# Products with the sample states moved into the projection stream of a two-layer hybrid decoder step

## The chip, the cores and the metric

The kernel runs on one core of a Trainium2 chip. The metric is the device time of one execution in microseconds (us). Its engines here are TensorE (PE, with its weight loads shown as PEld), VectorE (DVE), ScalarE (ACT), GpSimd (POOL) and SyncE (SP). Each has its own queue and takes its instructions in order; they wait for each other on semaphores.

## What is computed

One step of a decoder trunk with two layers: 256 prompt tokens of one sequence, and one new token for each of 8 samples, 264 columns in all. Each layer is RMSNorm, one input projection, a mixer of two parallel groups, one output projection, RMSNorm, and a channel mixer (a dense SwiGLU in layer 0, eight experts with the top two in layer 1). The part that matters here is the mixer's HGRN2 group with 4 heads of key and value width 128. Written for a single head of one sample (its q, k, v, forget gate f, and its matrix state S of 128 x 128), one new token gives

```
o     = (q * f) @ S + (q . k) * v
S_new = f[:, None] * S + outer(k, v)
```

The prompt uses the same recurrence in a chunked exact form that starts from a zero state. The heads' outputs o are then normalised over their 128 values, scaled and multiplied with a gate, and go with the other group's output into the output projection.

## The kernel before

All activations lie transposed: features on the 128 partitions, the 264 tokens in the free dimension, prompt first and samples in columns 256 to 263. Weights arrive as units of 1 MB through six `raw` buffers that SP loads. For each unit ACT makes the high part (`hi`, L441) and DVE the low part (`lo`, L714), and PE multiplies with three passes per tile (`mm3`, L1272 to L1274): high times high, high times low, low times high.

**The projection stream.** PE's `mixer` (L1306) loops over the 12 units u of the input projection. Each makes two column blocks of 8 x 3 passes over 264 columns into one of three PSUM banks, which ACT takes out (`z_out`). Between the units other small work is put by hand at given u. At u = 4 PE waits for the decayed queries `qd` (`qf_ready`) and starts the score products of the prompt. From then on each unit ends with one level of them (`level`, L1322), a ping-pong: PE multiplies, DVE takes the scores out (`take_level`) and extends keys and queries by another factor (`extend`). At u = 5 there is one product with ones (L1367) which sums q times k over the partitions for the samples, into bank 7; it signals `qk_done`. From u = 7 on a pair of gate products for the other group follows (`gate_pair`, L1341), into banks 3 and 7; it waits for DVE's convolution. At u = 10 the values are turned (L1347).

DVE's loop over u makes the low part of unit u and does the other work for units some steps back: at u = 8 (`CONV_LAG`) it takes `qk` out of bank 7 (L929), makes the convolution of the samples (L873) and of the first channel group (L858), and goes on with one group per u. In its step u = 13 it copies the samples' values and forms `own`, the term (q . k) * v (L938).

**The tail.** After the stream PE turns the decayed keys and makes the heads' outputs for the prompt (`in_chunk`, L1378), in float32 with two passes per product. Then come the products with the sample states, one for each sample and head: the state as the weights and one column of `qd` as the data, 32 products of 128 x 1, 64 passes (L1402). PE waits for its own count `st_read` and signals `o_done` once a layer:

```
                pe.wait_ge(st_landed, 16 * (l + 1))
                for b in range(NSAMPLE):
                    for h in range(HEADS):
                        col = NPROMPT + b
                        ins = pe.matmul(ps[:, h, col:col + 1], hstate[:, HEADS * b + h, :],
                                        qd[:, h, col:col + 1], start=True, stop=True)
                    ins.then_inc(st_read, 1)
                pe.wait_ge(st_read, NSAMPLE * (l + 1))
                pe.sem_inc(o_done, 1)
```

PE goes on with the final state of the prompt (L1411, waits for ACT's copies `k_tok`, L543), the sums of squares over a head (L1431, waits for ACT's squares, L569, and for the copy of the final state, L571), and the output projection (`out_part`), whose first half of the first four column blocks uses the other group's output alone. Meanwhile DVE finishes the other group with four scans (L968), waits for `o_done`, adds `own` to the sample columns (L972), copies the heads (L975) and multiplies the other group with its gate (L989). ACT loads its table for Ln (L431), squares the heads, copies the final state, makes the high part of the other group (`m_hi`, L565), and DVE its low part (`m_lo`, L995), for which the first output projection pass waits. The heads themselves follow through Ln and Exp (L576, L577).

The states `hstate` are loaded by POOL (L397), for layer 1 after layer 0's new states have been stored.

Of the kernel before, what the change touches and what calls it, by code (L numbers as in the profile page):

```python
# [22 lines left out]
ALU = mybir.AluOpType  # L23
# [6 lines left out]
NPROMPT, NSAMPLE = 256, 8  # L30
T = NPROMPT + NSAMPLE
HEADS = 4
# [44 lines left out]
def trunk(nc, x_prompt, x_sample, state_hgrn, state_lru, state_conv, norm1_g, w_in, lower_bounds,  # L77
# [5 lines left out]
    with ctx:  # L83
# [31 lines left out]
        hstate = at("hstate", end("small"), [HEADS * NSAMPLE, P])  # L115
# [5 lines left out]
        qd = at("qd", end("key"), [HEADS, T])  # L121
# [15 lines left out]
        v_s = at("v_s", end("k_s"), [HEADS, NSAMPLE])  # L137
        qk = at("qk", end("v_s"), [HEADS, NSAMPLE])
        own = at("own", end("qk"), [HEADS, NSAMPLE])
        heads = qd  # L140
# [34 lines left out]
        ps = ctx.enter_context(nc.psum_tensor("ps", [P, 8, 512], F32))  # L175
# [33 lines left out]
        lev_ready, st_read, gelu_ready = sem("lev_ready"), sem("st_read"), sem("gelu_ready")  # L209
# [4 lines left out]
        st_landed = sem("st_landed")  # L214
# [487 lines left out]
        def _(dve):  # L702
            steps = [0]

            def link(ins):
                steps[0] += 1
                ins.then_inc(dve_step, 1)
                dve.wait_ge(dve_step, steps[0])
# [86 lines left out]
            def mixer(l):  # L795
# [111 lines left out]
                for u in range(IN_UNITS + SPLIT - 1):  # L907
                    if u == 5 and l:
                        scale_forget()
                    if u == 6:  # L910
                        queries()
                    if u == LEVEL_LAG:
                        take(0, 0, None)
                        take(1, 1, None)
                        dve.wait_ge(sc_taken, SCORES * l + 2)
                    if u >= LEVEL_LAG:
                        extend(u - LEVEL_LAG)
                        take_level(u - LEVEL_LAG)
                    if EARLY[l] <= u < IN_UNITS + 2:
                        lo(ib + u)  # L920
                    if l == 0 and u == SPLIT - 1:
                        setup()
                    if l == 0 and u == SPLIT:
                        setup_masks()
                    if l == 0 and u == SPLIT + 2:
                        setup_rates()
                    if u == CONV_LAG:
                        dve.wait_ge(qk_done, l + 1)
                        link(dve.tensor_copy(qk[:, :, :], ps[:, 7, 0:HEADS * NSAMPLE].rearrange(  # L929
                            "p (j b) -> p j b", j=HEADS)))  # L930
                        conv_samples()
                    if CONV_LAG <= u < CONV_LAG + HEADS:
                        conv(u - CONV_LAG)
                    if u == IN_UNITS + 1:
                        dve.wait_ge(z_free, Z_BANKS + 24 * l + 20)
                        link(dve.tensor_copy(v_s[:, :, :], zv[:, :, NPROMPT:T]))
                        dve.sem_inc(vs_ready, 1)
                        link(dve.tensor_tensor(own[:, :, :], qk[:, :, :], v_s[:, :, :], ALU.mult))  # L938
                        dve.wait_ge(gates_ready, 8 * (l + 1))
                        link(dve.tensor_tensor(zq[:, :, :], zq[:, :, :], xc[:, :, :], ALU.mult))  # L940

# [25 lines left out]
                for j in range(HEADS):  # L967
                    link(dve.tensor_tensor_scan(xc[:, j, 0:NPROMPT], zf[:, j, 0:NPROMPT],  # L968
                                                zq[:, j, 0:NPROMPT], 0.0, ALU.mult, ALU.add))

                dve.wait_ge(o_done, l + 1)
                link(dve.tensor_tensor(heads[:, :, NPROMPT:T], ps[:, 0:4, NPROMPT:T], own[:, :, :],  # L972
                                       ALU.add))
                for h in range(HEADS):
                    dve.tensor_copy(heads[:, h, 0:NPROMPT], ps[:, h, 0:NPROMPT]  # L975
                                    ).then_inc(o_ready, 1)

                h0 = vecT[:, V_SLRU + 32 * l:V_SLRU + 32 * l + 32].rearrange("p (b j) -> p j b",
                                                                            j=HEADS)
# [289 lines left out]
        def _(pe):  # L1269
# [36 lines left out]
            def mixer(l, norm_n):  # L1306
# [44 lines left out]
                for u in range(IN_UNITS):  # L1351
                    pe.wait_ge(split, ib + u + 1)
                    for j in range(2):
                        t = 2 * u + j

                        pe.wait_ge(z_free, 24 * l + t + 1)
                        project(ib + u, j, t % Z_BANKS,
                                parts=(h_split, DC * norm_n) if t == 0 else None
                                ).then_inc(z_done, 1)
                    if u == 4:  # L1360
                        pe.wait_ge(qf_ready, l + 1)
                        scores(0, zq, 0)
                        scores(1, zq, 1)
                    if u >= 4:
                        level(u - 4)
                    if u == 5:
                        pe.matmul(ps[:, 7, 0:HEADS * NSAMPLE], ones[:, :],  # L1367
                                  qk[:, :, :].rearrange("p j b -> p (j b)"), start=True, stop=True
                                  ).then_inc(qk_done, 1)
                    if u == 10:  # L1370
                        pe.wait_ge(z_free, Z_BANKS + 24 * l + 20)
                        turn(16, zv, 0, v_turned)
                        turn(17, zv, 1, v_turned)
                    if u >= GATE_LAG and u < GATE_LAG + HEADS:
                        gate_pair(u - GATE_LAG)


                def in_chunk(c):  # L1378
                    pe.wait_ge(v_ready, 2 * l + c + 1)
                    pe.wait_ge(sc_taken, SCORES * l + (15 if c == 0 else 17))  # L1380
                    for h in range(HEADS):
                        if c == 0:
                            pe.matmul(ps[:, h, 0:P], v_tok[:, 0, h, :], sc[:, 0, h, :], start=True,
                                      stop=True)
                        else:
                            pe.matmul(ps[:, h, P:2 * P], v_tok[:, 1, h, :], sc[:, 1, h, :],
                                      start=True, stop=False)
                            pe.matmul(ps[:, h, P:2 * P], v_tok[:, 0, h, :], sc[:, 2, h, :],
                                      start=False, stop=True)

                turn(19, key, 1, kd_turned)
                pe.wait_ge(z_free, Z_BANKS + 24 * (l + 1))
# [2 lines left out]
                pe.wait_ge(kd_ready, l + 1)  # L1395
                turn(20, key, 0, kd_turned)
                in_chunk(1)
                pe.wait_ge(st_landed, 16 * (l + 1))
                for b in range(NSAMPLE):
                    for h in range(HEADS):  # L1400
                        col = NPROMPT + b
                        ins = pe.matmul(ps[:, h, col:col + 1], hstate[:, HEADS * b + h, :],  # L1402
                                        qd[:, h, col:col + 1], start=True, stop=True)
                    ins.then_inc(st_read, 1)
                pe.wait_ge(st_read, NSAMPLE * (l + 1))
                pe.sem_inc(o_done, 1)

                pe.wait_ge(kd_tok_ready, 2 * (l + 1))
                for h in range(HEADS):
                    for c in range(2):  # L1410
# [16 lines left out]
                for h in range(HEADS):  # L1427
                    pe.wait_ge(o_sq, HEADS * l + h + 1)
                    if h == 3:
                        pe.wait_ge(fin_ready, l + 1)  # L1430
                    ins = pe.matmul(ps[:, 4 + h, 0:T], ones[:, :], key[:, h, :], start=True,  # L1431
                                    stop=True)
# [290 lines left out]
```

## Time and profile before

| | |
|---|---|
| median of three runs | 1638.2 us (1634.22 to 1638.9) |
| the profiled execution, its own time | 1634.04 us |
| its span, first to last instruction | 1632.0 us |
| mean granted clock of TensorE in it | 0.977 |
| PE busy | 1582.3 us (97%) |
| DVE busy | 1294.7 us (79%) |
| ACT busy | 988.4 us (61%) |
| POOL busy | 23.0 us (1%) |

Busy time is a sum over stages with different limits, and PE's is modelled, since matmuls overlap. The list of waits says which engine stood still and for whom; the chain of waits follows the work that ended last back through the program. The granted clock (PEclk) is a share of 2.4 GHz: 1.0 is that level, 0.5 is 1.2 GHz, and a value between is a mean over a window in which it changed. Times in the timelines are microseconds from the first instruction; the profiled execution's own time is 2.0 us longer than its span.

### The profile page before, as it was taken

Reading aid. Unit: us, or ns where it says so; the run is one execution under the profiler, and the core shown is the slowest. Engines: PE = TensorE matmul, PEld = TensorE weight load, DVE = VectorE, ACT = ScalarE, POOL = GpSimd, SP = SyncE. Lnnn points to the kernel's source line nnn. Section 1 sums busy time; section 2 is a strip of 40 time slices with the busy share of each in tenths; the row PEclk is TensorE's granted clock in tenths of the full one; section 3 lists DMA queues with packets and bytes.
Section 4 is the critical chain, followed back from the end, with each engine's and each line's share of the span. In section 5 each row is a group of like instructions: output and inputs, shape, how many; then the busy total and the mean of one; then the engine's idle time right before and its main releaser. Section 6 shows DMA issues by size and latency. Waiting matters only on the chain.

```text
span 1632.0 us, 24683 instructions
## 1 busy us (share of the span) xinstructions
PE 1582.3 (97%) x8940; PEld 1367.3 (84%) x8940; DVE 1294.7 (79%) x1288; ACT 988.4 (61%) x826; POOL 23.0 (1%) x40
## 2 busy tenths in 40 slices
PE   6999899998999899999999999999999999999997
PEld 5999899998999778878888888888887887888885
DVE  4888666666867688888888888888888879888885
ACT  4455533335463367667767776776776766767772
POOL 2000100000000000000000000000000000000000
PEclk9999999999999599999999999999999999999999
DMA  9541654553331389989989989989999998997980
GB/s 292 182 141 53 222 198 160 200 180 130 130 104 53 112 308 367 352 292 373 359 283 357 377 294 340 372 304 339 363 320 321 369 337 309 361 372 274 365 325 27
DMA packets 211893, 433.00 MB, mean 265 GB/s; under 512 B 7064, under 2 KB 62800, under 8 KB 211856
## 3 DMA queue, kind: packets, MB, share of 16 engines
q1 hardware_dynamic: 208176, 421.59, 72.4%
q0 software_dynamic: 2848, 9.62, 1.7%
q10 hardware_dynamic: 832, 1.27, 0.2%
q8 instruction: 26, 0.43, 0.1%
q14 instruction: 11, 0.09, 0.0%
HBM read 426.57 MB, written 5.95 MB: 265 GB/s over the span
## 4 chain that ended last, share of the span: by engine, by line
PE 89%; DVE 5%; ACT 3%; issue 2%; DMA 1%; POOL 0%; DVEq 0%; ACTq 0%; SPq 0%
PE ps L1272 25%; PE ps L1273 25%; PE ps L1274 25%; PE ps L1556 3%; ACT w_hi L441 2%; DVE w_lo L714 2%; PE ps L1322 2%; PE ps L1603 2%; PE ps L1402 1%; PE ps L1288 1%; PE ps L1422 1%; DVE y_f L1179 1%; DVE hF L735 1%; PE ps L1570 0%; PE ps L1572 0%
## 5 line engine op out<-in xcount | busy, mean ns | idle before, releaser
L714 DVE TENSOR_TENSOR w_lo<-raw,w_hi 128x2048 fp32r<-128x2048 f32 x401 | 912.6, 2288 | 174.8 <-ACT w_hi L441 167.6
L441 ACT ACTIVATE w_hi<-raw 128x2048 fp32r<-128x2048 f32 x401 | 763.9, 1916 | 253.8 <-PE ps L1274 251.9
L1272 PE MATMUL ps<-w_hi,xg 128*128 128x512 f32 x896 | 360.5, 402 | 7.3 <-DVE w_lo L714 7.3
L1273 PE MATMUL ps<-w_lo,xg 128*128 128x512 f32 x896 | 355.3, 396 | 0.0
L1274 PE MATMUL ps<-w_hi,xg 128*128 128x512 f32 x896 | 354.9, 396 | 0.0
L1272 PE MATMUL ps<-h_hi,w_hi 128*128 128x264 f32 x736 | 216.0, 293 | 17.3 <-DVE h_lo L741 15.1
L1272 PEld LDWEIGHTS ps<-w_hi,xg 128*128 128x128 f32 x896 | 168.9, 189 | 53.1 <-DVE w_lo L714 16.5
L1274 PE MATMUL ps<-h_hi,w_lo 128*128 128x264 f32 x736 | 211.6, 287 | 0.0
L1273 PE MATMUL ps<-h_lo,w_hi 128*128 128x264 f32 x736 | 211.4, 287 | 0.0
L1274 PEld LDWEIGHTS ps<-w_hi,xg 128*128 128x128 f32 x896 | 168.9, 188 | 41.0
L1273 PEld LDWEIGHTS ps<-w_lo,xg 128*128 128x128 f32 x896 | 169.1, 189 | 36.4
L1272 PE MATMUL ps<-w_hi,gT 128*128 128x512 f32 x448 | 179.0, 400 | 0.0
L1273 PE MATMUL ps<-w_lo,gT 128*128 128x512 f32 x448 | 177.1, 395 | 0.0
L1274 PE MATMUL ps<-w_hi,gT 128*128 128x512 f32 x448 | 177.1, 395 | 0.0
L1272 PEld LDWEIGHTS ps<-h_hi,w_hi 128*128 128x128 f32 x736 | 141.4, 192 | 19.4 <-issue 16.0
L1273 PEld LDWEIGHTS ps<-h_lo,w_hi 128*128 128x128 f32 x736 | 142.0, 193 | 0.3
L1274 PEld LDWEIGHTS ps<-h_hi,w_lo 128*128 128x128 f32 x736 | 141.2, 192 | 0.0
L1272 PEld LDWEIGHTS ps<-w_hi,gT 128*128 128x128 f32 x448 | 84.2, 188 | 25.5 <-DVE w_lo L714 2.7
L1274 PEld LDWEIGHTS ps<-w_hi,gT 128*128 128x128 f32 x448 | 84.2, 188 | 20.3
L1273 PEld LDWEIGHTS ps<-w_lo,gT 128*128 128x128 f32 x448 | 84.2, 188 | 17.4
L676 ACT ACTIVATE gT<-ps 128x512 fp32r<-128x512 f32 x56 | 33.4, 597 | 66.9 <-PE ps L1603 66.9
L1556 PEld LDWEIGHTS ps<-pick,h_tok 128*128 128x128 f32 x432 | 55.0, 207 | 1.8 <-ACT h_tok L636 1.1
(267 smaller groups left out, 1568.7 us busy)
## 6 DMA issues: line engine op xcount, KB each, us to landing
raw<-in_moe_w_dram SPq DMA_DIRECT2D x336, 1024.0 KB, 5.9
raw<-in_ffn_w_dram SPq DMA_DIRECT2D x33, 1024.0 KB, 5.2
raw<-in_w_in_dram SPq DMA_DIRECT2D x24, 1024.0 KB, 5.7
raw<-in_w_out_dram SPq DMA_DIRECT2D x8, 1024.0 KB, 4.8
hstate<-in_state_hgrn_dram POOLq DMA_DIRECT2D x2, 2048.0 KB, 12.3
out_dram<-hstate POOLq DMA_DIRECT2D x2, 2048.0 KB, 9.2
x_rows<-in_x_prompt_dram SPq DMA_DIRECT2D x1, 1024.0 KB
out_dram<-y_rows ACTq DMA_DIRECT2D x2, 512.0 KB
```

The source lines that it names most:

```text
L441: act.activation(w_hi[:, s, :], raw[:, r, :], ACT.Copy).then_inc(hi_made, 1)
L676: act.activation(gT[:, 0, :, :].rearrange("p j n -> p (j n)"), ps[:, 2, :], ACT.Copy).then_inc(gT_hi, 1)
L714: dve.tensor_tensor(w_lo[:, s, :], raw[:, r, :], w_hi[:, s, :].bitcast(F32), ALU.subtract).then_inc(split, 1)
L735: dve.scalar_tensor_tensor(out=hF[:, c, :], in0=xT[:, c, :], scalar=vecT[:, gain + c:gain + c + 1], in1=rstd[:, 1, :], op0=ALU.mult, op1=A ...
L1179: dve.tensor_scalar(y_f[:, 512 * half:512 * half + 512], ps[:, 3 + half, :], gslot, None, ALU.mult).then_inc(y_gated, 1)
L1272: pe.matmul(out, l_hi, r_hi, start=start, stop=False)
L1273: pe.matmul(out, l_hi, r_lo, start=False, stop=False)
L1274: return pe.matmul(out, l_lo, r_hi, start=False, stop=stop)
L1288: ins = pe.matmul(ps[:, NORM_BANK[n], 0:T], ones[:, :], sq[:, c, :], start=(c == 0), stop=(c == DC - 1))
L1322: ins = pe.matmul(ps[0:P - half, bank, P * h + half:P * h + P], key[:, h, s:s + P - half], right[:, h, t + half:t + P], start=True, stop=True)
L1556: ins = pe.matmul(ps[:, 5 + half, P * c:P * c + P], h_tok[:, part, t, (4 * half + c) * P: (4 * half + c + 1) * P], pick[:, t, :], start=(t ...
L1603: ins = pe.transpose(ps[:, 2, P * j:P * j + P], ex_g[:, P * j:P * j + P], ident[:, :])
```

## The change

The 32 products with the sample states move from behind `in_chunk(1)` to u = 5 of the projection stream, ahead of L1367. They write 32 columns of bank 3 in place of the sample columns of the head banks, and signal `st_read` once a layer. DVE copies bank 3 into `own` at CONV_LAG, ahead of `qk`; in its step u = 13 it multiplies `qk` with the values in place and adds the product to `own`. In the tail it copies `own` into the sample columns. `o_done` is signalled by the last product of each head of `in_chunk(1)`, and DVE waits for it head by head. PE no longer waits for its own count.

```
--- before.py
+++ after.py
@@ -925,6 +925,9 @@
                     if l == 0 and u == SPLIT + 2:
                         setup_rates()
                     if u == CONV_LAG:
+                        dve.wait_ge(st_read, l + 1)
+                        link(dve.tensor_copy(own[:, :, :], ps[:, 3, 0:HEADS * NSAMPLE].rearrange(
+                            "p (j b) -> p j b", j=HEADS)))
                         dve.wait_ge(qk_done, l + 1)
                         link(dve.tensor_copy(qk[:, :, :], ps[:, 7, 0:HEADS * NSAMPLE].rearrange(
                             "p (j b) -> p j b", j=HEADS)))
@@ -935,7 +938,8 @@
                         dve.wait_ge(z_free, Z_BANKS + 24 * l + 20)
                         link(dve.tensor_copy(v_s[:, :, :], zv[:, :, NPROMPT:T]))
                         dve.sem_inc(vs_ready, 1)
-                        link(dve.tensor_tensor(own[:, :, :], qk[:, :, :], v_s[:, :, :], ALU.mult))
+                        link(dve.tensor_tensor(qk[:, :, :], qk[:, :, :], v_s[:, :, :], ALU.mult))
+                        link(dve.tensor_tensor(own[:, :, :], own[:, :, :], qk[:, :, :], ALU.add))
                         dve.wait_ge(gates_ready, 8 * (l + 1))
                         link(dve.tensor_tensor(zq[:, :, :], zq[:, :, :], xc[:, :, :], ALU.mult))
 
@@ -968,10 +972,9 @@
                     link(dve.tensor_tensor_scan(xc[:, j, 0:NPROMPT], zf[:, j, 0:NPROMPT],
                                                 zq[:, j, 0:NPROMPT], 0.0, ALU.mult, ALU.add))
 
-                dve.wait_ge(o_done, l + 1)
-                link(dve.tensor_tensor(heads[:, :, NPROMPT:T], ps[:, 0:4, NPROMPT:T], own[:, :, :],
-                                       ALU.add))
+                link(dve.tensor_copy(heads[:, :, NPROMPT:T], own[:, :, :]))
                 for h in range(HEADS):
+                    dve.wait_ge(o_done, HEADS * l + h + 1)
                     dve.tensor_copy(heads[:, h, 0:NPROMPT], ps[:, h, 0:NPROMPT]
                                     ).then_inc(o_ready, 1)
 
@@ -1364,6 +1367,13 @@
                     if u >= 4:
                         level(u - 4)
                     if u == 5:
+                        pe.wait_ge(st_landed, 16 * (l + 1))
+                        for b in range(NSAMPLE):
+                            for h in range(HEADS):
+                                col, to = NPROMPT + b, NSAMPLE * h + b
+                                ins = pe.matmul(ps[:, 3, to:to + 1], hstate[:, HEADS * b + h, :],
+                                                qd[:, h, col:col + 1], start=True, stop=True)
+                        ins.then_inc(st_read, 1)
                         pe.matmul(ps[:, 7, 0:HEADS * NSAMPLE], ones[:, :],
                                   qk[:, :, :].rearrange("p j b -> p (j b)"), start=True, stop=True
                                   ).then_inc(qk_done, 1)
@@ -1386,7 +1396,7 @@
                             pe.matmul(ps[:, h, P:2 * P], v_tok[:, 1, h, :], sc[:, 1, h, :],
                                       start=True, stop=False)
                             pe.matmul(ps[:, h, P:2 * P], v_tok[:, 0, h, :], sc[:, 2, h, :],
-                                      start=False, stop=True)
+                                      start=False, stop=True).then_inc(o_done, 1)
 
                 turn(19, key, 1, kd_turned)
                 pe.wait_ge(z_free, Z_BANKS + 24 * (l + 1))
@@ -1395,16 +1405,6 @@
                 pe.wait_ge(kd_ready, l + 1)
                 turn(20, key, 0, kd_turned)
                 in_chunk(1)
-                pe.wait_ge(st_landed, 16 * (l + 1))
-                for b in range(NSAMPLE):
-                    for h in range(HEADS):
-                        col = NPROMPT + b
-                        ins = pe.matmul(ps[:, h, col:col + 1], hstate[:, HEADS * b + h, :],
-                                        qd[:, h, col:col + 1], start=True, stop=True)
-                    ins.then_inc(st_read, 1)
-                pe.wait_ge(st_read, NSAMPLE * (l + 1))
-                pe.sem_inc(o_done, 1)
-
                 pe.wait_ge(kd_tok_ready, 2 * (l + 1))
                 for h in range(HEADS):
                     for c in range(2):
```

## Rows read from the trace of the kernel before

**Rows 1.** The page, part 4: shares of the chain of waits by engine.

```profile
PE 89%; DVE 5%; ACT 3%; issue 2%; DMA 1%; POOL 0%; DVEq 0%; ACTq 0%; SPq 0%
```

**Rows 2.** Waits of PE, 61 to 180 us: us in total, times, longest us.

```profile
PE ps L1272 <- DVE h_lo L741: 4.2, 1, 4.2
PE ps L1347 <- DVE sc L849: 1.3, 1, 1.3
```

**Rows 3.** PE in time order, stream of layer 0: start, us, instruction.

```profile
71.09 1.95 PE L1322 MATMUL ps<-qd,key 128*128 128x128 f32 x16
72.88 0.31 PE L1367 MATMUL ps<-qk,ones 128*128 128x32 f32 x2
73.02 0.37 PE L1272 MATMUL ps<-h_hi,w_hi 128*128 128x264 f32 x1
...
78.91 1.95 PE L1322 MATMUL ps<-qd,key 128*128 128x128 f32 x16
80.61 0.36 PE L1272 MATMUL ps<-h_hi,w_hi 128*128 128x264 f32 x1
```

**Rows 4.** PE in time order, tails of both layers.

```profile
126.75 8.82 PE L1402 MATMUL ps<-qd,hstate 128*128 128x1 f32 x64
...
140.81 0.36 PE L1272 MATMUL ps<-m_hi,w_hi 128*128 128x264 f32 x1
...
479.26 9.66 PE L1402 MATMUL ps<-qd,hstate 128*128 128x1 f32 x64
...
494.83 0.48 PE L1272 MATMUL ps<-m_hi,w_hi 128*128 128x264 f32 x1
```

**Rows 5.** DVE in time order, tail of layer 1.

```profile
489.12 0.19 DVE L972 TENSOR_TENSOR qd<-ps,own 128x32 f32<-128x32 f32 x1 [3.66 <-PEq L1406]
```

**Rows 6.** L1402 alone by window: us, PE busy (passes), PEld, PEclk, DMA, GB/s.

```profile
126.70:132.20 5.50, 5.45 (x49) 5.50 (x50) 0.99 0.01 3
132.20:135.72 3.52, 3.37 (x16) 3.29 (x16) 0.50 0.00 0
479.20:483.70 4.50, 4.44 (x41) 4.50 (x41) 0.99 0.00 2
483.70:489.07 5.37, 5.22 (x25) 5.13 (x25) 0.50 0.00 0
```

**Rows 7.** All engines by window: PE, PEld, DVE, ACT, POOL, PEclk, DMA, GB/s.

```profile
132.20:139.00 6.80, 6.65 (x32) 6.59 (x33) 3.77 (x12) 4.08 (x8) 0.00 (x0) 0.51 0.00 0
...
483.70:494.00 10.30, 10.15 (x45) 9.81 (x46) 5.43 (x14) 6.22 (x12) 0.00 (x0) 0.51 0.00 0
...
179.90:183.30 3.40, 3.34 (x14) 3.19 (x14) 3.40 (x11) 2.09 (x6) 0.00 (x0) 0.51 0.86 303
381.30:388.20 6.90, 5.84 (x25) 5.77 (x26) 5.59 (x17) 5.27 (x10) 0.00 (x0) 0.51 0.00 0
```

**Rows 8.** Instructions of the tile hstate: ns, first and last start us.

```profile
L397 POOL DMA_DIRECT2D hstate<-in_state_hgrn_dram x2: 1730/1753/1776, 11.9 to 183.4; - x2
```

**Rows 9.** DVE in time order, stream of layer 0.

```profile
78.56 0.18 DVE L929 COPY qk<-ps 128x32 f32<-128x32 f32 x1
```

**Rows 10.** ACT in time order, tail of layer 1.

```profile
482.97 0.58 ACT L543 ACTIVATE k_tok<-ps 128x512 f32<-128x512 f32 x1
...
487.26 0.20 ACT L431 ACTIVATE small<-small 128x1 f32<-128x1 f32 x1
489.86 1.36 ACT L569 ACTIVATE key<-qd 128x264 f32<-128x264 f32 x4 [2.40 <-DVE qd L975]
492.86 0.60 ACT L571 ACTIVATE s_fin<-ps 128x512 f32<-128x512 f32 x1 [1.64 <-PE ps L1411]
493.35 1.35 ACT L565 ACTIVATE m_hi<-xc 128x264 fp32r<-128x264 f32 x4
```

**Rows 11.** ACT in time order, tail of layer 0.

```profile
139.78 1.35 ACT L565 ACTIVATE m_hi<-xc 128x264 fp32r<-128x264 f32 x4
```

**Rows 12.** PE in time order, first projection pass behind the norm of layer 1.

```profile
382.36 0.56 PE L1272 MATMUL ps<-h_hi,w_hi 128*128 128x264 f32 x1 [4.18 <-DVE h_lo L741]
```

More of the change, by code:

```diff
@@ L927, in mixer @@
                     if u == CONV_LAG:
+                        dve.wait_ge(st_read, l + 1)
+                        link(dve.tensor_copy(own[:, :, :], ps[:, 3, 0:HEADS * NSAMPLE].rearrange(
+                            "p (j b) -> p j b", j=HEADS)))
                         dve.wait_ge(qk_done, l + 1)
@@ L937, in mixer @@
                         dve.sem_inc(vs_ready, 1)
-                        link(dve.tensor_tensor(own[:, :, :], qk[:, :, :], v_s[:, :, :], ALU.mult))
+                        link(dve.tensor_tensor(qk[:, :, :], qk[:, :, :], v_s[:, :, :], ALU.mult))
+                        link(dve.tensor_tensor(own[:, :, :], own[:, :, :], qk[:, :, :], ALU.add))
                         dve.wait_ge(gates_ready, 8 * (l + 1))
@@ L969, in mixer @@
                                                 zq[:, j, 0:NPROMPT], 0.0, ALU.mult, ALU.add))
-                dve.wait_ge(o_done, l + 1)
-                link(dve.tensor_tensor(heads[:, :, NPROMPT:T], ps[:, 0:4, NPROMPT:T], own[:, :, :],
-                                       ALU.add))
+                link(dve.tensor_copy(heads[:, :, NPROMPT:T], own[:, :, :]))
                 for h in range(HEADS):
+                    dve.wait_ge(o_done, HEADS * l + h + 1)
                     dve.tensor_copy(heads[:, h, 0:NPROMPT], ps[:, h, 0:NPROMPT]
@@ L1366, in mixer @@
                     if u == 5:
+                        pe.wait_ge(st_landed, 16 * (l + 1))
+                        for b in range(NSAMPLE):
+                            for h in range(HEADS):
+                                col, to = NPROMPT + b, NSAMPLE * h + b
+                                ins = pe.matmul(ps[:, 3, to:to + 1], hstate[:, HEADS * b + h, :],
+                                                qd[:, h, col:col + 1], start=True, stop=True)
+                        ins.then_inc(st_read, 1)
                         pe.matmul(ps[:, 7, 0:HEADS * NSAMPLE], ones[:, :],
@@ L1388, in in_chunk @@
                             pe.matmul(ps[:, h, P:2 * P], v_tok[:, 0, h, :], sc[:, 2, h, :],
-                                      start=False, stop=True)
+                                      start=False, stop=True).then_inc(o_done, 1)
                 turn(19, key, 1, kd_turned)
@@ L1397, in mixer @@
                 in_chunk(1)
[L1398 to L1406, printed above, removed]
                 pe.wait_ge(kd_tok_ready, 2 * (l + 1))
```

## The prediction

> **What bounds the kernel now.** I read the chain of waits first. It puts 89% of the span on PE [rows 1], so an instruction that leaves PE's path is worth its time and one that joins it costs its time, unless PE was waiting there anyway. So I next asked where PE waits around the two places the change touches. Over the whole of layer 0 from the stream's u = 5 to the norm after the mixer the list of waits has two entries for PE [rows 2]: 1.3 us for DVE's last score copies at u = 10 and 4.2 us for the norm. Between u = 4 and u = 10 it waited for nothing. PE's instructions in order of time say the same: u = 5 ends with its two score products (L1322), then the small product L1367, then the next projection pass, end to end; u = 6 has the same shape without L1367 [rows 3]. The projection stream has no hole on PE.
>
> In the tail the picture is different. There the 64 passes of the 32 one-column products (two passes each, float32) start right behind the last head product, at 126.75 us in layer 0 and 479.26 us in layer 1, and the first output projection pass starts at 140.81 and 494.83 us [rows 4]. These 14.06 and 15.57 us are what the change can shorten. Inside them DVE sat idle 3.66 us in layer 1 for `o_done` [rows 5].
>
> The windows that hold L1402 alone show what a pass costs [rows 6]. At first 49 passes take 5.50 us and 41 take 4.50 us, 0.11 us each, at a granted clock of 0.99, that is 2.4 GHz. Then the clock falls to 0.50 (1.2 GHz) while these products run, in both layers, 5.5 and 4.4 us after they began, and 16 passes take 3.52 us, 25 take 5.37 us: 0.22 us each. It stays low to 139.0 and 494.0 us, 6.8 and 10.3 us long [rows 7]. So a run of one-column products fills PE's time and still lets the clock go.
>
> **The change, part by part.**
>
> *Products into the stream (u = 5).* 64 passes a layer now stand between the score products and L1367, where PE has no idle time. What a thin pass costs in the stream is shown by L1367 itself: from L1322 to the next projection u = 5 needs 73.02 - 71.09 = 1.93 us, u = 6 needs 80.61 - 78.91 = 1.70 us [rows 3], so two 32-column passes cost 0.23 us, 0.115 each. The tail says 0.11 for the very instruction, and I take that: 64 x 0.11 = 7.0 us a layer (7.4 by L1367). To this comes the clock. In the tail it fell after about 5 us, so some 45 passes run at 2.4 GHz (5.0 us), the other 19 at 0.22 (4.2 us), and projections behind them run at 1.2 GHz until it returns. For a low stretch of 6.8 us (the middle of the four I read, 3.4, 6.8, 6.9 and 10.3 us [rows 7]) 2.6 us of it fall on projections and lose 1.3 us. Sum 5.0 + 4.2 + 1.3 = 10.5 us a layer, which is 7.0 plus half the low stretch. Bounds: 7.0 without a fall, 8.7 with 3.4 us low, 12.2 with 10.3 us. Two layers: +20.9 us, between +17.4 and +24.4 where the clock falls.
>
> The Trainium skill, "TensorE: Matmul & The Clock Gate", section "Back-to-back issue gap", gives a matmul of 1 to 64 columns about 60 cycles, a floor near 25 ns; by it the sum here would be an estimated 64 x 0.025 = 1.6 us a layer. No run here shows that for this form: the row has 0.11 us, and the row decides.
>
> *The waits that come with it.* PE's wait for the states moves from 126.75 to about 73 us in layer 0 and, by the same distance, from 479 to about 425 us in layer 1; the loads were issued at 11.9 and 183.4 us [rows 8], so it costs nothing. DVE gets a wait on `st_read` at CONV_LAG. Today DVE reaches that point at 78.56 us, with `qk_done` long there [rows 9]; with the products PE will be done at about 73 + 9 = 82 us, so DVE stands some 3.5 us. Behind it queue the conv of the samples and of group 0, for which PE's first gate pair waits; PE comes to that only after two further units of 7.8 us (78.91 - 71.09 [rows 3]), near 98 us. Level products for the next unit need nothing behind this wait. So the wait is hidden; without that cover it would cost its 3.5 us. DVE's two more small operations (a copy out of bank 3, an addition into `own`) cost nothing where DVE waits for PE.
>
> *Products out of the tail.* With them gone, what is late next? Not the heads: DVE's scans end at 489.12 - 3.66 = 485.46 us in layer 1 [rows 5], some 6 us after the last head product. So counting the heads one by one gains nothing, since all four are done when DVE arrives. Then ACT: it loads the table for Ln and is free at 487.26 + 0.20 = 487.46 us, 8.20 us after the last head product [rows 10], and it cannot square a head before. Behind that stand its four squares (492.86 - 1.64 - 489.86 = 1.36 us), the copy of the final state (493.35 - 492.86 = 0.49 us) [rows 10] and, from the first `m_hi` to the first output pass, 140.81 - 139.78 = 1.03 us in layer 0 [rows 4, 11], where nothing else held it. Sum 8.20 + 1.36 + 0.49 + 1.03 = 11.08 us against 14.06 and 15.57: gains of 2.98 and 4.49 us, 7.5 together. The small state products (L1411) drop out of this path: they wait for ACT's `k_tok` copy, which ends at 482.97 + 0.58 = 483.55 us [rows 10].
>
> *The clock in the tail.* That last wait leaves PE idle for 483.55 - 479.26 = 4.3 us, and then with only 24 passes until the output projection. Idle of this size is in the trace twice: PE waited 4.2 us at the norms [rows 2, 12], and the clock was at 0.51 for 3.4 us at one and, at the other, until 388.2 us, 5.8 us after PE resumed at 382.36 [rows 7, 12]. Today's tail has the clock back before the output projection begins. Afterwards I expect the first output passes at 1.2 GHz for 3.4 to 5.8 us, a loss of 1.7 to 2.9 us; I take 2.3 a layer, 4.6 together. At nothing it would be if the state products kept the clock up. The tail's net gain is then 7.5 - 4.6 = 2.9 us.
>
> *The sum.* +20.9 - 2.9 = +18.0 us. The profiled execution took 1634.0 us, which gives 1652.0; the median of the runs shown is 4.2 us above it, which would give 1656.2. I put the forecast in the middle, at 1654 us.
>
> **Rivals.**
>
> *The weight loads hide.* The products need 128 columns of weights and one of data. If PE fetched these weights under the projections' passes, the stream would take them at next to nothing, and only the tail would move: -2.9 us, or -7.5 without the clock's drop there; 1636.1 (the middle of profiled and median) - 2.9 = 1633 us, down to 1627. It decides if a pass in the stream costs under 2.9 / 128 = 0.02 us. The Trainium skill, "TensorE: Matmul & The Clock Gate", table at its head, row "Engine queue depth", says that TensorE pulls weight loads ahead of running matmuls, which is this rival's rule. Against it: in the tail the loads stood back to back with nothing to hide under but each other, and L1367 amid long passes still cost 0.115 [rows 3, 6]. Chance 0.06. Half hidden, it would be a change too small to see: 0.06.
>
> *The clock stays up in both places.* Then 14.0 - 7.5 = +6.5 us on 1636.1, about 1643. The fall in both layers of the trace speaks against it. Chance 0.07.
>
> *DVE's new wait becomes the bound.* It would add up to 3.5 us a layer, near +25 us, if the gate pair came before group 0's conv. The 16 us of distance speak against it. Chance 0.03.
>
> *The change does not do what it says*, in that per-head counting frees nothing: that is in my sum already.
>
> **How the numbers follow.** The forecast with its clock variants has 0.78. Its low end is 17.4 - 7.5 = +9.9 us on 1634.0, some 1643 or 1644; its high end 24.4 with the tail gaining 7.5 - 5.8 = 1.7, +22.7 on 1638.2, 1661. This leaves out the rivals and little of the forecast, so the range is 1643 to 1661. About 0.3%, 4.9 us, is what a measurement here can tell from no change. By the shift, the forecast, the steady clock and DVE's wait are slower (0.78 + 0.07 + 0.03 = 0.88), half hiding is the same (0.06), full hiding faster (0.06).
>
> **What would show it.** Right: L1402's line moves to 73 and about 425 us, 0.11 us a pass and 0.22 later; a granted clock of 0.5 for some microseconds behind it in the stream; the first projection of u = 6 about 9 us later than now; in the tail, squares right behind ACT's Ln table, output passes 11.1 us after the last head product, and a clock of 0.5 over the first of them. Wrong: PE showing waits in the stream before, passes under 0.05 us there, or a tail that shrinks by more than 7.5 us. The forecast falls if the projection's end moves by less than 4 us a layer.

## The result, and the profile after

The changed kernel takes 1654.08 us (median of 6 runs, 1653.05 to 1656.49), the kernel before in the same comparison 1637.42 us (6 runs, 1634.22 to 1639.35): a ratio of 1.0106 [1.0093, 1.012], 16.7 us slower. The forecast was 1654.0, in a range of 1643 to 1661. The profiled execution of the changed kernel took 1656.49 us, 2.4 us above its median; the one of before took 1634.04. So the two traces lie 22.4 us apart, further than the medians, and terms read from them have to be summed against that.

From the page of the changed kernel, the busy times and the shares of the chain of waits:

```profile
span 1654.6 us, 24687 instructions
...
PE 1594.6 (96%) x8940; PEld 1377.5 (83%) x8940; DVE 1295.8 (78%) x1292; ACT 988.4 (60%) x826; POOL 23.0 (1%) x40
...
PE 87%; DVE 6%; ACT 3%; issue 2%; DMA 1%; POOL 0%; DVEq 0%; ACTq 0%; SPq 0%
```

No engine took the place of another as the bound: the chain of waits is PE's as before [rows 1]. PE's list of waits, 61 to 192 us (us in total, times, longest us), answers to [rows 2]:

```profile
PE ps L1411 <- ACT k_tok L543: 4.2, 1, 4.2
PE ps L1275 <- DVE h_lo L741: 4.2, 1, 4.2
PE ps L1350 <- DVE sc L849: 1.3, 1, 1.3
PE ps L1431 <- ACT key L569: 0.6, 1, 0.6
PE ps L1325 <- DVE qd L817: 0.4, 1, 0.4
```

The two entries of before are there with the same sizes, and no entry for the states has come. New are the two of the tail, L1411 and L1431, where PE used to be busy with the products, and 0.4 us at the first score level of u = 4 (L1325 at 61.16 us), ahead of the products. The stream of both layers, PE in time order (start, us, instruction), answers to [rows 3]:

```profile
70.94 1.95 PE L1325 MATMUL ps<-qd,key 128*128 128x128 f32 x16
72.72 10.58 PE L1374 MATMUL ps<-qd,hstate 128*128 128x1 f32 x64
...
83.59 0.57 PE L1275 MATMUL ps<-h_hi,w_hi 128*128 128x264 f32 x1
...
433.85 1.95 PE L1325 MATMUL ps<-qd,key 128*128 128x128 f32 x16
435.63 11.58 PE L1374 MATMUL ps<-qd,hstate 128*128 128x1 f32 x64
...
447.49 0.57 PE L1275 MATMUL ps<-h_hi,w_hi 128*128 128x264 f32 x1
```

From the last score level of u = 5 to the next projection it is now 83.59 - 70.94 = 12.65 us in layer 0 and 13.64 us in layer 1; it was 1.93 [rows 3] and 1.92. The same products cut at the fall of the clock (window, then PE busy (passes), PEld, PEclk, DMA share, GB/s; L1374 alone), as in [rows 6]:

```profile
72.70:76.10 3.40, 3.38 (x31) 3.40 (x32) 1.00 0.76 263
76.10:83.20 7.10, 7.10 (x35) 7.10 (x34) 0.50 0.44 148
435.60:438.00 2.40, 2.37 (x22) 2.40 (x22) 0.98 1.08 374
438.00:447.10 9.10, 9.10 (x44) 9.10 (x43) 0.50 0.38 120
```

A pass takes 0.11 us, and 0.20 to 0.21 us once the clock is at 1.2 GHz. The clock falls 3.4 and 2.4 us after the products begin. How long it stays down, in the stream and in the tail, is in the windows of all engines (PE, PEld, DVE, ACT, POOL, PEclk, DMA share, GB/s), as in [rows 7]:

```profile
76.10:86.40 10.30, 10.30 (x50) 10.30 (x50) 4.67 (x14) 0.00 (x0) 0.00 (x0) 0.50 0.31 103
438.00:451.60 13.60, 13.60 (x65) 13.60 (x65) 6.86 (x18) 0.00 (x0) 0.00 (x0) 0.50 0.25 80
...
141.00:151.20 10.20, 7.71 (x26) 6.57 (x27) 9.28 (x21) 8.87 (x16) 0.00 (x0) 0.50 0.00 0
506.20:516.50 10.30, 8.52 (x30) 7.41 (x31) 9.31 (x23) 8.97 (x16) 0.00 (x0) 0.50 0.01 2
```

In the first two PE is busy for all of the 10.3 and 13.6 us, and has half its clock. The two further kernels below that keep the 32 products in one run at u = 5, the single count and the late read, show the same two lengths in their traces (10.2 and 13.7 us), so these are no accident of one execution. The projections of u = 6 behind the products pay for the rest of these stretches: in layer 0 they take 90.71 - 83.59 = 7.12 us (to the next score level) where they took 78.91 - 73.02 = 5.89 [rows 3], in layer 1 7.72. The tails of both layers, PE in time order, as [rows 4]:

```profile
138.33 0.39 PE L1398 MATMUL ps<-sc,v_tok 128*128 128x128 f32 x2
...
142.91 3.78 PE L1411 MATMUL ps<-v_tok,k_tok 128*128 128x128 f32 x16 [4.18 <-ACT k_tok L543]
147.27 3.89 PE L1431 MATMUL ps<-key,ones 128*128 128x264 f32 x8 [0.58 <-ACT key L569]
150.58 0.77 PE L1275 MATMUL ps<-m_hi,w_hi 128*128 128x264 f32 x1
...
502.82 0.39 PE L1398 MATMUL ps<-sc,v_tok 128*128 128x128 f32 x2
...
515.07 0.80 PE L1275 MATMUL ps<-m_hi,w_hi 128*128 128x264 f32 x1
```

The tail is counted from where the products with the states used to start, 0.22 us after the last two head passes begin. From there to the first output pass it takes 150.58 - 138.33 - 0.22 = 12.03 us, and 12.03 us in layer 1 too, against 14.06 and 15.57 [rows 4]. PE stands 4.18 us for ACT's copy, up to 142.91; the clock falls at 141.0, while it stands, and the 16 + 8 passes behind that run at 1.2 GHz. ACT in the same stretch of layer 0, as [rows 10, 11]:

```profile
146.56 0.20 ACT L431 ACTIVATE small<-small 128x1 f32<-128x1 f32 x1
146.79 1.36 ACT L569 ACTIVATE key<-qd 128x264 f32<-128x264 f32 x4
148.06 0.57 ACT L571 ACTIVATE s_fin<-ps 128x512 f32<-128x512 f32 x1
148.59 1.36 ACT L565 ACTIVATE m_hi<-xc 128x264 fp32r<-128x264 f32 x4
```

ACT goes from its table to the squares, the copy and `m_hi` without a wait. It is free at 146.76, 8.21 us after the last head product. Where the time went, in the two traces:

| place | before | after | difference |
|---|---|---|---|
| stream, layer 0: products | 1.93 | 12.65 | +10.72 |
| stream, layer 0: projections of u = 6 | 5.89 | 7.12 | +1.23 |
| stream, layer 1: products | 1.92 | 13.64 | +11.72 |
| stream, layer 1: projections of u = 6 | 5.89 | 7.72 | +1.83 |
| tail, layer 0: to the first output pass | 14.06 | 12.03 | -2.03 |
| tail, layer 0: first four output blocks, first half | 5.93 | 6.32 | +0.39 |
| tail, layer 1: to the first output pass | 15.57 | 12.03 | -3.54 |
| tail, layer 1: the same blocks | 6.04 | 6.66 | +0.62 |

The stream costs 25.5 us and the tail gives 4.6 back, 20.9 of the 22.6 us between the spans. The other 1.7 us arise in the routing of layer 1, at 546 to 564 us of the kernel before, and most of them by the clock: 20 passes that take 2.00 us before, at a granted clock of 1.00, take 3.21 us after, at 0.60. The change does not touch this code, and the kernel without the products (below) loses 2.1 us at the same place against the same trace, so the products' time is not in it. Whether the change moved the clock there or the one execution traced of before was lucky stays open.

DVE's new wait is where it was looked for, at CONV_LAG (DVE in time order, layer 0, as [rows 9]; 5.90 us in layer 1), and its copy of the first head in the tail (L978, behind the first wait for `o_done`) comes without idle time, where it used to stand, as [rows 5]:

```profile
83.34 0.19 DVE L929 COPY own<-ps 128x32 f32<-128x32 f32 x1 [4.89 <-PE ps L1374]
...
141.89 2.87 DVE L972 TENSOR_TENSOR_SCAN xc<-zf,zq 128x256 f32<-128x256 f32 x4
144.79 0.18 DVE L975 COPY qd<-own 128x32 f32<-128x32 f32 x1
145.01 0.42 DVE L978 COPY qd<-ps 128x256 f32<-128x256 f32 x1
```

### The profile page after: what moved, and what is told of

Read it like the earlier page. It is cut to its first block, busy times and chain, and to the rows that moved or that the text cites. A ratio compares the mean times of both kernels' runs of the same rounds, so it can differ in the third digit from the quotient of the medians.

```text
span 1654.6 us, 24687 instructions
## 1 busy us (share of the span) xinstructions
PE 1594.6 (96%) x8940; PEld 1377.5 (83%) x8940; DVE 1295.8 (78%) x1292; ACT 988.4 (60%) x826; POOL 23.0 (1%) x40
## 4 chain that ended last, share of the span: by engine, by line
PE 87%; DVE 6%; ACT 3%; issue 2%; DMA 1%; POOL 0%; DVEq 0%; ACTq 0%; SPq 0%
PE ps L1275 25%; PE ps L1276 24%; PE ps L1277 24%; PE ps L1556 3%; DVE w_lo L714 2%; ACT w_hi L441 2%; PE ps L1325 2%; PE ps L1603 1%; PE ps L1374 1%; PE ps L1291 1%; PE ps L1422 1%; DVE y_f L1182 1%; DVE hF L735 1%; PE ps L1431 0%; PE ps L1570 0%
```

## The experiments

The theory: on a PE without idle time each thin pass costs its own 0.11 us, the run of them costs the clock besides, and the waits and the counting cost and bring nothing. The rivals: the cost is DVE's new wait; the passes are cheap and the clock is all; or the tail has become slower. All kernels but the last are edits of the changed one; the last is an edit of the kernel before. They were timed in two sets of runs, each with the kernel before in it (1635.59 us in the first set, 1636.61 in the second with the two runs and the moving states; 1637.42 beside the change). Ratios are to the kernel before. The runs of most kernels spread over 2 to 5 us, so a difference of two medians from different sets is good to about 2 us.

**The products left out.** PE's wait for the states stays.

```diff
                     if u == CONV_LAG:
-                        dve.wait_ge(st_read, l + 1)
-                        link(dve.tensor_copy(own[:, :, :], ps[:, 3, 0:HEADS * NSAMPLE].rearrange(
-                            "p (j b) -> p j b", j=HEADS)))
                         dve.wait_ge(qk_done, l + 1)
...
                         pe.wait_ge(st_landed, 16 * (l + 1))
-                        for b in range(NSAMPLE):
-                            for h in range(HEADS):
...
-                        ins.then_inc(st_read, 1)
```

> The changed kernel without the 32 products at all: the sample states are not read, and the samples' head columns hold only their own (q.k)*v term. Theory (the products' passes fill PE in the stream, and the clock falls with them): the stream's cost of 25.5 us in the profiled execution (11.95 in layer 0, 13.55 in layer 1) goes and the tail's gain of 4.6 us stays, so about 1633 us, 4 to 5 us below the kernel before; the list of PE's waits in the stream stays empty. Rival (the stream takes the products for nothing and the new waits of the tail or of DVE cost the time): 1645 us or more.

Measured: 1629.75 us (1629.5 to 1631.34), ratio 0.9965 [0.9951, 0.9978]. The tail without the products is worth 5.8 us, and the products in the stream cost 1654.08 - 1629.75 = 24.3 us. Each kernel against the kernel before of its own set (+16.7 and -5.8) makes that 22.5, and the single count and the late read below, with the same products and from the same set as this one, make it some 26; the table's 25.5 lies among these. In this trace the clock is at 1.00 through both streams (60 to 125 and 400 to 475 us), so the fall there comes with the products. The tails of this kernel, PE of both layers in time order:

```profile
125.81 0.39 PE L1388 MATMUL ps<-sc,v_tok 128*128 128x128 f32 x2
...
134.74 2.19 PE L1421 MATMUL ps<-key,ones 128*128 128x264 f32 x8 [0.84 <-ACT key L569]
137.10 0.36 PE L1271 MATMUL ps<-m_hi,w_hi 128*128 128x264 f32 x1 [0.16 <-DVE m_lo L994]
...
475.21 0.39 PE L1388 MATMUL ps<-sc,v_tok 128*128 128x128 f32 x2
...
487.45 0.79 PE L1271 MATMUL ps<-m_hi,w_hi 128*128 128x264 f32 x1
```

and the windows of all engines over both tails (PE, PEld, DVE, ACT, POOL, PEclk, DMA share, GB/s):

```profile
126.00:137.10 11.10, 5.92 (x27) 4.73 (x26) 8.97 (x19) 10.05 (x16) 0.00 (x0) 0.85 0.00 0
...
475.60:487.50 11.90, 7.14 (x25) 6.10 (x25) 9.80 (x21) 10.38 (x16) 0.00 (x0) 0.61 0.00 1
```

In layer 0 the clock is back early (0.85 on the mean) and the tail takes 137.10 - 125.81 - 0.22 = 11.07 us; the prediction's sum of ACT's steps was 11.08, and the output pass waits for `m_lo` here, as that sum has it. In layer 1 it stays low (0.61) and the tail takes 487.45 - 475.21 - 0.22 = 12.02. So the same code has a tail of 11.1 or 12.0 us by the clock, and in the low case PE is busy with the eight sums of squares up to the output pass and does not wait for `m_lo`.

**One count a layer** in place of one per head:

```diff
+                dve.wait_ge(o_done, l + 1)
                 for h in range(HEADS):
-                    dve.wait_ge(o_done, HEADS * l + h + 1)
...
-                in_chunk(1)
+                in_chunk(1).then_inc(o_done, 1)
```

> The changed kernel with o_done signalled once a layer, by the last head's product, and waited for once. Theory (all four heads are done 6 us before DVE comes to copy them): no difference from the changed kernel, 1654 us within its own spread of 2 us, and DVE still goes straight from its scans to the copies. Rival (the count by heads lets the first squares start earlier): up to 1 us a layer slower, 1656 us.

Measured: 1656.25 us (1653.47 to 1656.47), ratio 1.0117 [1.0102, 1.0132]. That is the rival's figure, but the interval overlaps the change's, 1.0093 to 1.012, and the time alone can't tell them apart. The traces do: the changed kernel's DVE comes to the first head's copy 145.01 - 138.55 = 6.5 us after the last head product, with no wait at L978, and in the kernel with one count the tails take 12.03 us in both layers, as in the changed one. So counting the heads one by one brings nothing.

**DVE's read put later.** The product with ones goes ahead of the 32, and DVE reads bank 3 only behind its first convolution:

```diff
+                    if j == 0:
+                        dve.wait_ge(st_read, l + 1)
+                        link(dve.tensor_copy(own[:, :, :], ps[:, 3, 0:HEADS * NSAMPLE].rearrange(
...
                     if u == CONV_LAG:
-                        dve.wait_ge(st_read, l + 1)
...
                     if u == 5:
+                        pe.matmul(ps[:, 7, 0:HEADS * NSAMPLE], ones[:, :],
...
                         pe.wait_ge(st_landed, 16 * (l + 1))
```

> The changed kernel with the ones product ahead of the 32 products and DVE's read of bank 3 put behind the taps of conv group 0, so that DVE's stand of 4.9 and 5.9 us at u = 8 goes. Theory (that stand is hidden, PE needs nothing behind it for more than 10 us): no change, 1654 us within 2. Rival (DVE's new wait is on the path): up to 10.8 us faster, 1643 us.

Measured: 1655.7 us (1652.28 to 1656.98), ratio 1.0112 [1.0097, 1.0127]. DVE's stand shrinks from 4.89 to 0.74 us in layer 0 (below, DVE in time order) and from 5.90 to 2.03 in layer 1, and the time stays:

```profile
83.42 0.19 DVE L870 COPY own<-ps 128x32 f32<-128x32 f32 x1 [0.74 <-PE ps L1378]
```

The rival that DVE's wait is the cost falls.

**The products dealt out** in groups of one or two samples (8 or 16 passes) over u = 4 to 6, each group with a column block of the projection on at least one side; the product with ones goes ahead of its group, and DVE's read is as in the last one:

```diff
+                def read_states(*samples):
+                    for b in samples:
...
+                        if j and u in (5, 6):
+                            read_states(*((1, 2) if u == 5 else (5, 6)))
...
+                        read_states(0)
+                    if u == 6:
+                        read_states(7)
...
+                        read_states(3, 4)
```

> The changed kernel with the 32 products dealt out over u = 4 to 6 in groups of 8 or 16 passes, each between projections of 264 columns; DVE reads them late, inside the conv of group 0. Theory (half of the stream's cost above 7.0 us a layer is the clock, which falls in the long run of one-column passes): the clock stays at 2.4 GHz in the stream, a pass costs 0.11 us, the stream's cost falls from some 25 to 14 us, so about 1644 us (1641 to 1647). Rival (the place of the passes costs, not the clock): no change, 1654 us.

Measured: 1643.92 us (1643.41 to 1645.61), ratio 1.005 [1.0036, 1.0064]. The windows of all engines over the stream in both layers:

```profile
60.00:90.00 30.00, 29.54 (x252) 29.14 (x251) 21.40 (x37) 7.54 (x11) 0.00 (x0) 1.00 0.32 106
...
410.00:450.00 40.00, 40.00 (x343) 40.00 (x342) 26.74 (x42) 10.68 (x17) 0.00 (x0) 1.00 0.32 106
```

and one group of 16 passes with the projection pass behind it:

```profile
75.24 1.93 PE L1359 MATMUL ps<-qd,hstate 128*128 128x1 f32 x16
77.03 0.37 PE L1276 MATMUL ps<-h_hi,w_hi 128*128 128x264 f32 x1
```

The clock stays at 1.00 in the stream, and the passes cost what they cost anywhere: 1643.92 - 1629.75 = 14.2 us over the kernel without them, 14.2 / 128 = 0.111 us each; the group above takes (77.03 - 75.24) / 16 = 0.112. Against the change it gains 1654.08 - 1643.92 = 10.2 us, against the late read, its nearest neighbour in the same set, 11.8. That is the price of the clock: the 24.3 us split into 14.2 for passes and 10.2 for the clock, the latter good to about 2 us. In the tails of this kernel the clock does fall, as in the one without products.

The Trainium skill, "TensorE: Matmul & The Clock Gate", table at its head, row "Engine queue depth", has TensorE pull weight loads ahead of running matmuls; the first rival took from it that the loads hide under the projections' passes. The measured 0.111 us a pass shows nothing hidden for groups of 8 and 16 in this form, which have mostly each other to hide under. Single products between wide passes were not tried.

**Two runs of 32 passes**, at u = 5 and u = 6, 3.5 us each, to see whether a shorter run leaves the clock alone:

```diff
-                        for b in range(NSAMPLE):
+                    if u in (5, 6):
+                        for b in range(4 * (u - 5), 4 * (u - 5) + 4):
                             for h in range(HEADS):
...
+                    if u == 6:
                         ins.then_inc(st_read, 1)
```

> The changed kernel with the 32 products in two runs of 32 passes (3.5 us each), one at u = 5 and one at u = 6, with the late read of DVE. In the kernel before the clock fell 4.4 and 5.5 us after a run began. Theory (a run has to last that long): no fall, the same as the products dealt out in small groups, 1644 us. Rival (the clock falls after any run of thin products, only later): the low stretch comes with a shorter run, 1648 to 1654 us.

Measured: 1650.5 us (1647.14 to 1654.04), ratio 1.0084 [1.0069, 1.01]. The expectation of my theory, no fall, did not come; the time lies in the rival's range. The products alone by window (PE busy (passes), PEld, PEclk, DMA share, GB/s):

```profile
73.70:77.30 3.60, 3.56 (x32) 3.58 (x32) 1.00 0.74 256
86.60:90.20 3.60, 3.54 (x32) 3.60 (x32) 1.00 0.00 0
433.60:438.20 4.60, 4.55 (x32) 4.60 (x32) 0.76 0.61 210
```

the stretches right behind the two runs of layer 0, and the first run of layer 1 with what follows it, all engines:

```profile
77.20:81.00 3.80, 3.80 (x21) 3.80 (x21) 3.59 (x8) 0.00 (x0) 0.00 (x0) 0.56 0.11 32
91.00:95.00 4.00, 4.00 (x23) 4.00 (x22) 3.93 (x6) 0.12 (x1) 0.00 (x0) 0.57 0.00 0
433.60:443.00 9.40, 9.40 (x56) 9.40 (x56) 8.66 (x19) 0.72 (x1) 0.00 (x0) 0.64 0.57 196
```

In layer 0 each run of 3.5 us is done at full clock, and the clock falls behind it, onto the wide projections, for some 3.5 us. The products look innocent in their own window; the loss is in the next. In layer 1 the clock falls inside the first run already (0.76 there) and stays low to 443 (0.51 from 436 on); the second run, from 448.2 to 451.8, is done at full clock again, with a fall behind it (0.57 from 453 to 457). So all four runs are followed by a fall. Over the kernel without products, from the other set, this one costs 1650.5 - 1629.75 = 20.8 us, 14.2 for the passes and some 6 or 7 for the clock; single runs of it lie 7 us apart.

**The tail, with the states as moving data.** The products go back to the tail, with another shape: the state moves (128 columns), and the weights are 32 columns, zero but for one column of `qd`, so that all 64 passes add into one 32 x 128 tile, which DVE copies and PE turns once. POOL makes the weights, and `o_done` is counted by heads as in the change.

```diff
                 in_chunk(1)
...
+                pe.wait_ge(qm_ready, l + 1)
+                for r in range(HEADS * NSAMPLE):
+                    h, b = r // NSAMPLE, r % NSAMPLE
+                    ins = pe.matmul(ps[0:HEADS * NSAMPLE, 0, T:T + P], qm[:, r, :],
+                                    hstate[:, HEADS * b + h, :], start=(r == 0), stop=(r == 31))
+                ins.then_inc(st_read, 1)
```

> The products back in the tail, behind the last head product, with the operands swapped: each state is the moving operand (128 columns) and the weights are 32 columns that are zero but for one column of qd, all 32 products adding into one 32 x 128 tile, which DVE copies between two scans and PE turns with one transpose; POOL builds the zeros and the diagonal. PE's 4.2 us of idle time in the tail take the 64 passes. Theory (the tail without products is bound by ACT at 11.1 us after the last head product, and loses to the clock only where PE is idle): at about 0.055 to 0.08 us a pass the products end before ACT's Ln table is loaded, the clock stays at 2.4 GHz, and the time is that of the kernel without products or up to 3 us below it, 1627 to 1630 us, 6 to 9 us under the kernel before. Rival (the passes cost as much as the one-column ones, 7 us, or the zeros come late): the tail grows by 2 us a layer, 1634 us.

Measured: 1632.72 us (1630.76 to 1634.34, 10 runs), ratio 0.998 [0.9971, 0.9989]: 3.9 us under the kernel before, and faster than both. PE and then ACT of layer 0 in time order:

```profile
126.93 7.17 PE L1417 MATMUL ps<-hstate,qm 128*32 128x128 f32 x64
...
139.96 0.36 PE L1287 MATMUL ps<-m_hi,w_hi 128*128 128x264 f32 x1 [1.41 <-DVE m_lo L1010]
...
135.86 1.36 ACT L578 ACTIVATE key<-qd 128x264 f32<-128x264 f32 x4 [0.82 <-DVE qd L990]
...
138.92 1.36 ACT L574 ACTIVATE m_hi<-xc 128x264 fp32r<-128x264 f32 x4 [1.22 <-DVEq L1005]
```

and the windows of all engines over both tails:

```profile
126.90:140.00 13.10, 11.25 (x91) 10.27 (x90) 9.11 (x20) 10.14 (x16) 0.00 (x0) 1.00 0.00 1
478.20:491.30 13.10, 11.25 (x91) 10.26 (x90) 9.11 (x20) 10.13 (x16) 0.00 (x0) 1.00 0.00 1
```

The theory had the clock right and the pass wrong, and its 1627 to 1630 us did not come. A pass costs 7.17 / 64 = 0.112 us, no less than before, as the rival had it; rows of the kernel before could have told, since the 16 passes of L1322 with 128 moving columns take 72.88 - 71.09 = 1.79 us there, 0.112 each [rows 3]. But the clock stays at 1.00 through both tails. They take 13.13 us each where they took 14.06 and 15.57, together 3.4 us less. That is 2.05 us more than ACT's chain of 11.08, and it is the length of ACT's two waits for DVE, 0.82 + 1.22 us: DVE in turn stands 1.90 us until the products are done (L981). So the products stay where ACT's chain hides most of them, and cost the clock nothing. Without any products the kernel is only some 2 to 3 us faster (1632.72 - 1629.75 = 3.0; against the kernel before of each set -3.9 and -5.8).

The Trainium skill, "TensorE: Matmul & The Clock Gate", section "LDWEIGHTS (loading the stationary operand)", gives a load its columns divided by 1.2 in nanoseconds: an estimated 107 ns for 128 columns and 27 for 32. The first agrees with the pace of the change's loads (3.40 us for 32, 0.106 each, at full clock; 0.21 at half of it). A load's own record lasts longer: at full clock 192 ns for 128 columns (L1402 in the kernel before), 138 for 64 (L1322 there) and 110 for 32 (L1417 here). From one to the next a column costs 0.84 to 0.88 ns, near the Trainium skill's figure, but over a fixed part of some 84 ns that its formula does not have; there the measurement decides. The 0.108 us from load to load here (PEld 6.91 us for 64) is no price of a load of 32 columns: the 128 moving columns of each pass go through in between.

## Why the prediction was right

The time came out at the forecast (1654.08 against 1654.0), and its mechanism held; but two of its terms were too small, with opposite signs, and part of the agreement is owed to that. That it came within 0.1 us is luck besides: the forecast was +18.0 on a base of 1636.1, measured were +16.7 on 1637.42, and the two differences of 1.3 us cancel.

- *PE has no hole in the stream, so the products cost their time.* Held: 0.111 us a pass, 14.2 us for 128, against 14.0.
- *The clock falls during the products.* Held in both layers, and as a cost of its own it is shown by the dealt-out kernel (10.2 us, good to about 2). **Mis-sized:** the prediction took "a low stretch of 6.8 us (the middle of the four I read)"; it measured 10.3 and 13.6 us, beginning 3.4 and 2.4 us after the products did and not 5. The formula, passes plus half the low stretch, holds with these: 14.1 + 23.9 / 2 = 26.0 us against 25.5 read. So a layer cost 11.95 and 13.55 us instead of 10.5, the first inside the bound of 12.2, the second past it. What failed is the choice of the middle of the four stretches: two of them, 3.4 and 6.9 us, followed idle time at the norms, and only 6.8 and 10.3 had been made by these products; even the longer was too short for layer 1. By medians the stream's 22 to 26 us (24.3 in the nearest difference) lie around the upper bound of 24.4.
- *The waits cost nothing.* Held: no wait of PE for the states in the list, and DVE's stand (4.9 and 5.9 us, 3.5 forecast) is hidden, shown by the late read.
- *Counting the heads one by one frees nothing.* Held, shown by DVE without a wait at L978 and by the tails of the single count.
- *Without the products the tail is ACT's chain, 11.08 us.* Held where the clock came back early: 11.07 us with the products left out. ACT was free 8.21 us after the last head product (8.20 forecast). The last term, 1.03 us from `m_hi` to the output pass, was read from layer 0 of the kernel before as if nothing else held that pass; PE shows no idle time before it, it was busy up to 140.81. The size was right even so: 137.10 - 136.06 = 1.04 us without the products, where the pass does wait for `m_lo`.
- *The clock in the tail costs 2.3 us a layer, on the output passes.* The fall came with the idle 4.2 us as forecast. **Mis-sized, and in another place:** in both layers the eight sums of squares (3.31 us from their start to the output pass in layer 0) held the first output pass 0.95 us past 11.08, and the output blocks lost only 0.39 and 0.62 us. That is 1.3 and 1.6 us a layer. The tail's net gain was 4.6 us in the traces, and 5.8 by the kernel without products, whose first tail had the clock back early, against 2.9.
- *The sum.* +20.9 - 2.9 = +18.0 was forecast; 25.5 - 4.6 = +20.9 was read from the traces, and 16.7 measured between medians. The profiled run of the change was 2.4 us above its median and that of before 3.4 under its own. The kernel without products splits it by medians: +24.3 for the stream and 1629.75 - 1635.59 = -5.8 for the tail, +18.5. That is 1.8 us more than the 16.7, because the kernel before was 1.8 us faster in that set (1635.59 against 1637.42).

The rivals: hidden weight loads are refuted by the price of a pass in the dealt-out kernel. The steady clock, forecast at 1643 with +6.5, is what that kernel is in the stream, at 1643.92 with +8.3; in its tails the clock still fell (0.90 and 0.70 on the mean of 128 to 145 and 488 to 505 us), and it takes another order of the work to get there. DVE's wait as the bound is refuted by the late read.

## What to carry to other kernels

Before work is moved into a stage, look whether the engine that runs it ever waits there: if not, the move costs the work's full time, and what the old place gives back is only the distance to whoever is late next (here 11.08 us of ACT's steps instead of 14.1 and 15.6). A long run of matmuls with one moving column filled PE's time and let its clock fall here, at the cost of the wide work behind them too; dealt out among wide ones, or turned round so that the wide operand moves, they left it up. Read the granted clock behind a run of thin passes as well as in it.

## What the runs showed that was not expected

- PE was busy for all of 10.30 and of 13.60 us by the records, and had 0.50 of its clock in both: being busy by the trace did not keep the clock up there.
- Three of four runs of 3.5 us of one-column passes were done at full clock, and the clock fell after they ended, on projections; in the fourth it fell inside the run. Groups of 8 and 16 passes among projections left it at 1.00. Nothing between these was tried.
- A float32 pass with 32 weight columns and 128 moving ones cost 0.112 us, as one with 128 weight columns and one moving column, and only the first kind kept the clock at 1.00; whether more moving columns or fewer weight columns did that was not separated. What sets its 0.112 us is not shown. A sign that the moving columns do: in the kernel before eight float32 passes with 264 of them take 140.81 - 139.09 = 1.72 us (L1431, clock 1.00), 0.215 each.
